# Turning x1 by a diagonal of its inverse root, two x tiles ahead of the vector, and modulation sums by transposes

### What does this kernel compute?

```
mod = silu(c) @ ada_w + ada_b
sh1, sc1, gt1, sh2, sc2, gt2 = split(mod, 6)
h = rms_norm(x, norm_mix_g) * (1 + sc1) + sh1
y = retention(h, w_in, w_out)        # q, k, v, g; decayed causal scores; gated, normed heads
x = x + (1 + gt1) * y
h = rms_norm(x, norm_mlp_g) * (1 + sc2) + sh2
x = x + (1 + gt2) * (square(relu(h @ w1)) @ w2)
return rms_norm(x, final_norm_g)
```

### What was edited?

Four edits. The vector of constants is issued by SyncE after the first two x tiles instead of before them. The sums over the four modulation groups come from two transposes and one reduction on VectorE (`turn_mod1`), instead of two products with `quad_first`; the rows of `quad_rows` are made later. The high and low parts of the first two MLP units are made ahead of x1, and the low part of the third after gain and shift on VectorE. And x1 is not scaled and transposed, but multiplied as it is by a diagonal matrix that holds the inverse root (`diag`), its first chunk in a bank of its own.

```diff
@@ -248,7 +249,7 @@
 
         late_rows = sb("late_rows", [P, 2 * QUARTER])
         bias_rows = sb("bias_rows", [P, 2 * QUARTER])
-        quad_first = sb("quad_first", [P, 1])
+        mod1_cols = sb("mod1_cols", [P, 2, KT])
         cond_cols = sb("cond_cols", [P, KT, QUAD])
         vecs = sb("vecs", [P, N_VEC])
         cond = sb("cond", [P, KT])
...
@@ -318,7 +320,7 @@
         V_BANKS = [0, 1, 7, 6]
         Z_BANKS = [5, 2, 3, 4]
         SC2_BANK, SH2_BANK = 7, 4
-        H2_BANKS = [7, 6]
+        H2_BANKS = [3, 7, 7, 7, 6, 6, 6, 6]
         HID_BANKS = [(0, 1), (3, 4)]
         HID_T_BANKS = [5, 2]
         Y2_BANKS = [7, 6]
@@ -376,8 +378,9 @@
 
         @block.sync
         def _(sp):
-            sp.dma_start(vecs[:, :], vec).then_inc(consts_in, 16)
             for p, unit in enumerate(STREAM):
+                if p == 2:
+                    sp.dma_start(vecs[:, :], vec).then_inc(consts_in, 16)
                 if unit == ("w", W_Q):
                     sp.dma_start(trig_own[:, :, :, :], trig_own_d).then_inc(trig_own_in, 16)
                 if unit == ("w", W_K23):
@@ -651,15 +654,10 @@
             weights_hi(W_OUT + 7, VT - 7)
 
 
+            weights_hi(W_MLP, 2)
             for n in range(2):
                 act.wait_ge(x1_made, n + 1)
                 act.activation(x1n[:, half(n)], x1[:, half(n)], ACT.Square, accum_out=x_sq[:, 0, n:n + 1]).then_inc(x1_squared, 1)
-                if n == 0:
-                    weights_hi(W_MLP, 1)
-            weights_hi(W_MLP + 1, 1)
-            for n in range(2):
-                act.wait_ge(x1_scale, 1)
-                act.activation(x1n[:, half(n)], x1[:, half(n)], ACT.Copy, scale=x_sq[:, 0, 3:4]).then_inc(x1n_made, 1)
             weights_hi(W_MLP + 2, 1)
             act.wait_ge(mods2_done, 3)
             def h2_high(j):
@@ -669,8 +667,8 @@
 
             for j in range(4):
                 h2_high(j)
-                act.wait_ge(h2_turned, 2)
-                act.activation(h2_whole[:, chunk(4 + j)], bank[H2_BANKS[1]][:, chunk(j)], ACT.Identity,
+                act.wait_ge(h2_turned, 3)
+                act.activation(h2_whole[:, chunk(4 + j)], bank[H2_BANKS[4 + j]][:, chunk(j)], ACT.Identity,
                                scale=gains[:, 1, 4 + j:5 + j], bias=shifts[:, 1, 4 + j:5 + j]).then_inc(h2_made[1], 1)
             for j in range(4, KT):
                 h2_high(j)
@@ -743,15 +741,11 @@
             for i, c in enumerate((C_GMIX, C_GMLP)):
                 last = v.tensor_scalar(gain32[:, i, :], vecs[:, c:c + KT], float(D) ** 0.5, None, ALU.mult)
             last.then_inc(vec_done, 1)
-            v.reduce_sum(quad_first[:, :], ident[:, 0:P:QUAD], axis=mybir.AxisListType.X)
             dve.wait_ge(setup_done, 1)
             dve.wait_ge(cond_done, 1)
             for k in range(KT):
                 last = v.tensor_scalar(cond_cols[:, k, :], ones[:, 0:QUAD], cond[:, k:k + 1], None, ALU.mult)
             last.then_inc(cond_cols_done, 1)
-            for g in range(GROUPS):
-                last = v.tensor_scalar(quad_rows[:, g, :], ones[:, :], ident[:, g * QUAD:g * QUAD + 1], None, ALU.mult)
-            last.then_inc(quads_done, 1)
 
             def read_x(i):
 
@@ -778,11 +772,13 @@
 
                 if kt == 0:
                     dve.wait_ge(vec_done, 1)
+                dve.wait_ge(mod1_turned, kt + 1)
+                v.reduce_sum(mod1_cols[:, :, kt], mod1_sum(kt).rearrange("p (m g q) -> p m g q", m=2, q=QUAD)[:, :, :, 0],
+                             axis=mybir.AxisListType.X).then_inc(mod1_summed, 1)
                 dve.wait_ge(mod1_summed, kt + 1)
-                sums = mod1_sum(kt)
-                v.scalar_tensor_tensor(gains[:, 0, kt:kt + 1], sums[:, 0:1], bias1[:, 0, kt:kt + 1], gain32[:, 0, kt:kt + 1],
+                v.scalar_tensor_tensor(gains[:, 0, kt:kt + 1], mod1_cols[:, 0, kt:kt + 1], bias1[:, 0, kt:kt + 1], gain32[:, 0, kt:kt + 1],
                                        ALU.add, ALU.mult)
-                v.tensor_tensor(shifts[:, 0, kt:kt + 1], sums[:, 1:2], adab[SH1][:, kt:kt + 1], ALU.add).then_inc(mods1_done, 1)
+                v.tensor_tensor(shifts[:, 0, kt:kt + 1], mod1_cols[:, 1, kt:kt + 1], adab[SH1][:, kt:kt + 1], ALU.add).then_inc(mods1_done, 1)
 
             scale_x(0)
             scale_x(1)
@@ -818,6 +814,9 @@
             for part in range(2):
                 h_low(2, part)
             mods1(3)
+            for g in range(GROUPS):
+                last = v.tensor_scalar(quad_rows[:, g, :], ones[:, :], ident[:, g * QUAD:g * QUAD + 1], None, ALU.mult)
+            last.then_inc(quads_done, 1)
             for kt in range(3, KT):
                 for part in range(2):
                     make_h(kt, part)
@@ -1006,6 +1005,7 @@
             dve.wait_ge(mods2_done, 1)
             v.tensor_tensor(gains[:, 1, :], gains[:, 1, :], gain32[:, 1, :], ALU.mult).then_inc(mods2_done, 1)
             weights_lo(W_OUT + 7, VT - 7)
+            weights_lo(W_MLP, 2)
 
 
             dve.wait_ge(row_read, 1)
@@ -1025,24 +1025,25 @@
                     .then_inc(sum_sem, 1)
 
             row_rms(0, x1_squared, x1_sum)
-            weights_lo(W_MLP, 1)
 
             dve.wait_ge(mod_cols_done, 2)
             v.tensor_tensor(shifts[:, 1, :], bank[SH2_BANK][:, 0:KT], adab[SH2], ALU.add).then_inc(mods2_done, 1)
-            weights_lo(W_MLP + 1, 2)
+            dve.wait_ge(x1_scale, 1)
+            v.tensor_scalar(diag[:, :], ident[:, :], x_sq[:, 0, 3:4], None, ALU.mult).then_inc(diag_made, 1)
 
             dve.wait_ge(mods2_done, 3)
-            dve.wait_ge(h2_turned, 1)
 
             def h2_low(j):
                 dve.wait_ge(h2_hi, j + 1)
                 low(h2t[:, 1, j, :], h2_whole[:, chunk(j)], h2t[:, 0, j, :]).then_inc(h2_read, 1)
 
             for j in range(4):
-                v.tensor_scalar(h2_whole[:, chunk(j)], bank[H2_BANKS[0]][:, chunk(j)], gains[:, 1, j:j + 1],
+                dve.wait_ge(h2_turned, 1 if j == 0 else 2)
+                v.tensor_scalar(h2_whole[:, chunk(j)], bank[H2_BANKS[j]][:, chunk(j)], gains[:, 1, j:j + 1],
                                 shifts[:, 1, j:j + 1], ALU.mult, ALU.add).then_inc(h2_made[0], 1)
                 if j:
                     h2_low(j - 1)
+            weights_lo(W_MLP + 2, 1)
             for j in range(3, KT):
                 h2_low(j)
 
@@ -1128,12 +1129,12 @@
                                   start=i == 0, stop=i == 1)
                     last.then_inc(mod1_acc, 1)
 
-            def mod1_cols(kt):
+            def turn_mod1(kt):
 
                 pe.wait_ge(mod1_read, kt + 1)
                 for m in range(2):
-                    last = mm(mod1_sum(kt)[:, m:m + 1], mod1_rows[:, kt, chunk(m)], quad_first[:, :], start=True, stop=True)
-                last.then_inc(mod1_summed, 1)
+                    last = nc.tensor.transpose(mod1_sum(kt)[:, chunk(m)], mod1_rows[:, kt, chunk(m)], ident[:, :])
+                last.then_inc(mod1_turned, 1)
 
             def late_mods(batch):
 
...
@@ -1187,7 +1188,7 @@
             wait_h(0, 1)
             pe.wait_ge(xt_raw[1], TT)
             first_keys(0, LATE[:1])
-            mod1_cols(2)
+            turn_mod1(2)
             first_keys(0, LATE[1:])
             wait_h(1, 1)
             first_keys(1, LATE)
...
@@ -1363,11 +1364,11 @@
             mod_row(gt2_sum, (5, 2))
 
 
-            for n in range(2):
-                pe.wait_ge(x1n_made, n + 1)
-                for i in range(4):
-                    last = nc.tensor.transpose(bank[H2_BANKS[n]][:, chunk(i)], x1n[:, chunk(4 * n + i)], ident[:, :])
-                last.then_inc(h2_turned, 1)
+            pe.wait_ge(diag_made, 1)
+            for j in range(KT):
+                last = mm(bank[H2_BANKS[j]][:, chunk(j % 4)], x1[:, chunk(j)], diag[:, :], start=True, stop=True)
+                if j in (0, 3, 7):
+                    last.then_inc(h2_turned, 1)
 
             def turn_hidden(b):
                 for n in range(2):
```

More of the change, by code:

```diff
@@ L221, in build @@
                 rowsum = sb("rowsum", [P, HALF], into=first)
-                sb("rowsum_pad", [P, HALF], into=first)
+                diag = sb("diag", [P, P], into=first)
+                sb("rowsum_pad", [P, HALF - P], into=first)
                 gt2_sum = sb("gt2_sum", [P, D], into=first)
@@ L281, in build @@
         cond_cols_done, quads_done = sem("cond_cols_done"), sem("quads_done")
-        mod1_acc, mod1_read, mod1_summed, mods1_done = sem("mod1_acc"), sem("mod1_read"), sem("mod1_summed"), sem("mods1_done")
+        mod1_acc, mod1_read, mod1_turned = sem("mod1_acc"), sem("mod1_read"), sem("mod1_turned")
+        mod1_summed, mods1_done = sem("mod1_summed"), sem("mods1_done")
         mod_added, late_acc, late_made, bias_in = sem("mod_added"), sem("late_acc"), sem("late_made"), sem("bias_in")
@@ L295, in build @@
         y_gated, x1_made, x1_squared, x1_sum, x1_scale = sem("y_gated"), sem("x1_made"), sem("x1_squared"), sem("x1_sum"), sem("x1_scale")
```

(8 more changed lines are left out.)

### What did one profiled run look like?

The page is one execution under the profiler, slowest core; times in us unless marked ns, Lnnn a source line. Parts: engine busy times, 40 slices in busy tenths (PEclk is TensorE's granted clock), DMA queues, the critical chain, the costliest instruction groups (busy, mean ns, idle before and its releaser), DMA issues.

```text
span 399.3 us, 5060 instructions; the slowest of 8 cores (393.4 to 399.3 us)
## 1 busy us (share of the span) xinstructions
PE 365.0 (91%) x1886; PEld 291.8 (73%) x1886; DVE 280.6 (70%) x380; ACT 213.3 (53%) x307; POOL 37.9 (9%) x48
## 2 busy tenths in 40 slices
PE   0777999997999999999999999989969999999993
PEld 0555767775768888889888887767847888888882
DVE  2566353692204589965799639988868989888874
ACT  2575142530001265857541239878359998797952
POOL 0321000065112240000000000011010000000000
PEclk9999899999999999999999999999998999999998
DMA  7999849157997059999999955699999999999901
GB/s 180 345 339 334 265 131 250 66 157 222 292 285 256 4 191 302 338 333 337 306 291 332 344 201 160 225 291 328 333 343 338 325 317 340 342 334 321 314 9 53
DMA packets 29058, 104.53 MB, mean 262 GB/s; under 512 B 3493, under 2 KB 3625, under 8 KB 28906
## 3 DMA queue, kind: packets, MB, share of 16 engines
q1 hardware_dynamic: 28522, 102.83, 79.7%
q0 software_dynamic: 368, 1.31, 1.0%
q10 hardware_dynamic: 144, 0.07, 0.1%
HBM read 103.67 MB, written 0.52 MB: 261 GB/s over the span
## 4 chain that ended last, share of the span: by engine, by line
PE 47%; issue 27%; DVE 15%; DMA 6%; ACT 3%; POOL 1%; SPq 0%; POOLq 0%; DVEq 0%; ACTq 0%
PE bank L1092 13%; PE bank L1094 12%; PE bank L1093 12%; DVE wsplit L722 7%; DMA stage<-mod_in 4%; PE bank L1302 4%; DMA stage<-xtok_in 2%; PE bank L1127 2%; PE bank L1116 1%; DVE bank L959 1%; DVE ut L722 1%; DVE z L978 1%; ACT wsplit L484 1%; ACT xt L512 1%; DVE zt L722 1%
## 5 line engine op out<-in xcount | busy, mean ns | idle before, releaser
L484 ACT ACTIVATE wsplit<-stage 128x1024 fp32r<-128x1024 f32 x61 | 63.3, 1061 | 78.1 <-PE bank L1094 44.1
L722 DVE TENSOR_TENSOR wsplit<-stage,wsplit 128x1024 fp32r<-128x1024 f32 x61 | 75.5, 1277 | 17.2 <-ACT wsplit L484 17.0
L1092 PE MATMUL bank<-xt,wsplit 128*128 128x512 f32 x128 | 52.7, 412 | 3.7 <-DVE xt L722 2.2
L1094 PE MATMUL bank<-xt,wsplit 128*128 128x512 f32 x128 | 50.6, 395 | 0.0
L1093 PE MATMUL bank<-xt,wsplit 128*128 128x512 f32 x128 | 50.6, 395 | 0.0
L722 DVE TENSOR_TENSOR wsplit<-mlp_stage,wsplit 128x1024 fp32r<-128x1024 f32 x32 | 37.4, 1220 | 6.3 <-ACT wsplit L484 6.2
L1092 PEld LDWEIGHTS bank<-xt,wsplit 128*128 128x128 f32 x128 | 24.4, 190 | 13.1 <-issue 3.7
L484 ACT ACTIVATE wsplit<-mlp_stage 128x1024 fp32r<-128x1024 f32 x32 | 31.7, 1059 | 0.0
L1094 PEld LDWEIGHTS bank<-xt,wsplit 128*128 128x128 f32 x128 | 24.4, 191 | 5.5
L1092 PE MATMUL bank<-wsplit,h2t 128*128 128x512 f32 x64 | 26.0, 406 | 2.6 <-DVE h2t L722 2.6
L1093 PEld LDWEIGHTS bank<-xt,wsplit 128*128 128x128 f32 x128 | 24.5, 191 | 4.6
(11 more groups left out here) (177 smaller groups left out, 738.2 us busy)
## 6 DMA issues: line engine op xcount, KB each, us to landing
stage<-weights_in SPq DMA_DIRECT2D x61, 512.0 KB, 10.1
mlp_stage<-weights_in SPq DMA_DIRECT2D x32, 512.0 KB, 13.1
stage<-mod_in SPq DMA_DIRECT2D x31, 512.0 KB, 8.6
rows_stage<-weights_in SPq DMA_DIRECT2D x15, 512.0 KB, 12.3
stage<-xtok_in SPq DMA_DIRECT2D x11, 512.0 KB, 10.4
zt_stage<-weights_in SPq DMA_DIRECT2D x8, 512.0 KB, 9.4
keys_stage<-mod_in SPq DMA_DIRECT2D x7, 512.0 KB, 11.6
x_stage<-weights_in SPq DMA_DIRECT2D x7, 512.0 KB, 9.9
```

The lines of the kernel that those rows point to most:

```text
L484: act.activation(split_part(s, 0), staged_unit(p), ACT.Copy).then_inc(hi_made, 1)
L722: return v.tensor_tensor(into, value, high.bitcast(F32), ALU.subtract)
L1092: mm(into, stationary(0), moving(0), start=start, stop=False)
L1094: return mm(into, stationary(1), moving(0), start=False, stop=stop)
```

### How long did it take before?

| what | value |
|---|---|
| time, median of 3 runs | 400.41 us (400.24 to 401.23) |
| the profiled execution's own time | 401.2 us |
| its span, slowest core (core 1) | 399.3 us (all cores 393.4 to 399.3) |
| busy: PE, DVE, ACT, POOL | 365.0, 280.6, 213.3, 37.9 us |
| PE busy from 296 to 304 us, granted clock there | 5.22 us, 0.79 |
| PE, DVE, ACT busy from 304 to 330 us | 26.00, 24.32, 25.15 us |
| PE busy from 330 to 390 us | 60.00 us |
| PE busy from 41 to 75 us | 34.00 us |
| moved by DMA | 104.53 MB, mean 262 GB/s |
| inverse root of a tile at the start (L434, POOL) | 0.57 us each |
| transposes of x1n (L1369, PE), eight | 1.27 us, from 296.17 |
| fourth MLP unit: low parts of units four to six, its first product | 3.50 us from 303.44, 305.85 |
| second and first half of y read by DVE (L1018) | 291.43, 288.77 |
| group sums of one modulation step (L1135, PE), in the chain | 0.34 us |
| eight transposes of half-tiles at the start (L1116, PE) | 1.04 to 1.10 us |

### Faster or slower?

Run time went down by 0.53%.

| | before | after |
|---|---|---|
| time, median | 400.33 us (400.01 to 401.23, 4 runs) | 398.41 us (397.97 to 398.68, 4 runs) |
| ratio, 95% interval | | 0.9947 (0.9929 to 0.9966) |
| spans of the cores, profiled execution | 393.4 to 399.3 us | 388.2 to 396.7 us |
| busy: PE, DVE, ACT, POOL | 365.0, 280.6, 213.3, 37.9 us | 363.1, 282.4, 211.6, 37.2 us |

The kernel became 1.9 us faster; 398.0 was forecast. Timed a second time, in a later session and with nine runs, the same change measured 0.9918 (0.9887 to 0.9948) against before, which is 3.3 us of 401.24. The two intervals overlap.

A forecast was written before the change was run, and what follows sets the result against it. The prediction took the gap between mixer and MLP as the only one on the path that sets the end, with the start counted as nothing: 400.4 - 2.4 = 398.0 us, range 396.9 to 399.5 us.

The forecast's parts named there:

- The path: Between mixer and MLP: the only gap on the path that sets the end; TensorE busy behind it, so gains are kept.
- The moved splits: Two weight splits ahead of x1: VectorE reads the first half of y about 1.3 us later, the second as before.
- The shorter root: Inverse root on GpSimd after x1: 0.57 us instead of 1.47 with VectorE idle, 0.9 us saved.
- The turns: Eight full f32 products with the diagonal before the MLP: 0.22 us each, 1.8 us together, against 1.3 for the transposes.
- The fourth unit: Fourth MLP unit's split on ScalarE: starts at 300.8 to 301.8 instead of 302.35 us; TensorE gains 1.8 to 2.8, term 2.4.
- The start: First x tiles: late vector moves core 0's first square from 5.57 to about 8.1 us; transfers set this stretch, counted as nothing.

### Why was the prediction right, and which term was mis-sized?

The main cause of the gain is the order of the splits on VectorE and ScalarE between x1 and the MLP. With only that order changed, and x1 scaled and transposed as before, the time from the second half of x1 to the second half of x2 (the stretch) fell from 101.15 to 97.5 us (one execution, its eight cores within 0.2 us), as much as with the whole change (97.6). The whole kernel with only the edits around x1 measured 0.9905 (0.9875 to 0.9935) of before. What the change of order on VectorE and that on ScalarE are worth each is not separated.

Times from the second half of x1, one core of each kernel (us), show how:

| | before | diagonal alone | splits alone | whole change |
|---|---|---|---|---|
| inverse root on GpSimd takes | 1.47 | 1.47 | 0.56 | 0.56 |
| first turn of x1 on TensorE | 4.01 | 3.57 | 3.10 | 2.66 |
| first MLP product | 7.89 | 6.89 | 5.19 | 4.52 |
| ScalarE starts the fourth MLP unit | 10.19 | 9.18 | 7.49 | 7.54 |
| first product of the fourth unit | 13.69 | 11.65 | 9.94 | 10.00 |
| second half of x2 | 101.15 | 99.25 | 97.54 | 97.59 |

**The path.** The prediction took the wait between x1 and the MLP as the only gap on the path, with TensorE full behind it, so that a gain is kept. Right: after the fourth unit all three new kernels keep what they have, to 0.2 us over the 88 us that follow. On core 4 after, TensorE is busy for 26.00 of 26.00 us and 60.00 of 60.00 us in the two windows from 304 to 390. The moved splits were said to delay VectorE's reading of the first half of y by about 1.3 us and to leave the second: after, the two readings start 1.62 us apart (290.85 and 292.47, core 4) instead of 2.66 (288.77 and 291.43), so the first moved by about 1.0 us.

**The shorter root.** It was said to fall from 1.47 to 0.57 us once VectorE is idle. It took 0.56 us with the splits moved, and 1.47 us with only the diagonal, where VectorE again subtracts two tiles in SBUF during the root. ScalarE isn't the cause: it split a unit during the short root of the whole change too (1.04 us from 294.56, the root from 294.94). The Trainium skill, "GPSIMD Engine Reference", section 1 "Specifications", says that GpSimd's interfaces to SBUF are shared with VectorE, with contention when VectorE has two inputs in SBUF; the traces agree.

**VectorE free at the turns.** Before, VectorE read the turned x1 only 2.7 us behind the first transpose, because the low part of the third MLP unit stood in front: VectorE waited 1.57 us for the high part, which ScalarE made behind the scalings, and then took 1.23 us, from 297.72. With that low part behind gain and shift it read 0.8 us behind the first transpose. With the order alone the first MLP product came 2.7 us earlier (5.19 against 7.89); 0.9 of it is the root, and the rest, 1.8 us, goes with this reading, which moved 1.9 us closer to the transposes and which the prediction did not price by itself.

**The turns.** Full products with the diagonal were put at 1.8 us against 1.3 for the transposes; they took 2.05 us (16 passes). The first MLP product was placed at 296.8 to 297.5, 4.6 to 5.3 us behind x1; it came at 4.52.

**The fourth unit: the term that was mis-sized.** The prediction named the right brake, the split of the fourth MLP unit behind all of h2, the input of the MLP, on ScalarE, and a wait in front of its product. That wait is there (0.83 us). But it had ScalarE begin that split only 0.5 to 1.5 us earlier, and from it took 2.4 us as the gain (the 1.2 us of slack and the 0.5 to 1.5 us add up to 1.7 to 2.7, not to the 1.8 to 2.8 that it gave). ScalarE began 2.65 us earlier (7.54 against 10.19), the fourth unit's product came 3.7 us earlier, and the stretch gained 3.55 us. Taken at whole durations, ScalarE's eight steps of 0.30 and 0.45 us for the first four chunks would need 0.75 us a pair; the trace shows a pair every 0.55 us.

**The clock, which the sum left out.** Before, from 300.56 to 303.54 us, MLP products started 0.43 us apart instead of 0.23, and the granted clock was 0.79 over 296 to 304 us, a mean of the full 2.4 GHz and of 1.2 GHz; TensorE had been idle for 1.3 us, had made the transposes in 1.3 us, and had been idle for 2.6 us just before. Seven such steps cost 1.4 us. That is also why the fourth unit did not wait before: at full speed its product would have come about 4.2 us behind the first, at 12.1 us from x1 (an estimate from the 18 products of the kernel with only the diagonal), ahead of its low part (12.45); it came at 13.69. This slack of 1.2 us was all used up after. With TensorE idle for at most 1.3 us before the first product, the three new kernels kept a granted clock of 1.00 from 296 to 304 us on all eight cores. Before, core 1:

```profile
296.00:304.00 8.00, 5.22 (x18) 3.96 (x19) 5.15 (x15) 6.33 (x17) 0.00 (x0) 0.79 1.00 350
```

The whole change, core 4 (columns: us, then busy us of PE, PEld, DVE, ACT, POOL, then granted clock, share of DMA and GB/s):

```profile
296.00:304.00 8.00, 7.16 (x38) 5.64 (x39) 6.48 (x15) 6.35 (x16) 0.00 (x0) 1.00 1.01 336
```

With only the diagonal core 4 shows this:

```profile
296.00:304.00 8.00, 6.36 (x35) 5.12 (x35) 6.73 (x16) 5.47 (x15) 0.00 (x0) 1.00 1.00 332
```

The Trainium skill, "TensorE: Matmul & The Clock Gate", Part 1, says that a gate sets this clock to half or to full by how busy TensorE has been recently; the trace agrees, 0.79 before against 1.00 after.

**What the diagonal is worth.** Alone it gives 1.9 us. On top of the moved splits it gives nothing in the stretch: the first MLP product comes 0.67 us earlier, and the fourth unit comes no earlier, because ScalarE waits 0.68 us for all eight turns before its first gain and shift and starts the fourth unit's split at 7.54 against 7.49 us.

**The start.** It was counted as nothing. The late vector moved the first square about as said (8.69 us on core 0, about 8.1 forecast). The reason given for its costing nothing failed: the third square was to wait for its tile until 11.70 as before, but on core 0 it started at 13.45, and with only the vector late it came 1.4 us later on the mean of the cores. The delay faded behind that, to 0.9 us at the fifth square and 0.4 us at the last low part of h near 76 us. Alone the late vector measured 1.0013 (0.9992 to 1.0033), and the whole change 398.04 us with the vector first against 397.95. The group sums by transposes were never run alone. Together with the late vector and without the edits around x1 they measured 1.0032 (1.0003 to 1.0061); the whole change was 0.6 us above the edits around x1 alone in the medians, within the intervals. So the start may cost 1 us or somewhat more on the slowest core; how much is not settled.

**Why 398.4 and not 396.8.** The 3.5 us that every core gained between x1 and x2 would have made 396.8 of 400.3; the first measurement kept 1.9. In the profile the slowest core had come to x1 1.05 us later than before. That goes with the wait for the late modulation weights near 90 us and a lower granted clock beside it: in the profile after, core 0 waited for nothing and reached x1 at 284.6 us, core 1 waited 3.4 us, had a granted clock of 0.80 to 0.85 from 90 to 110 us, and reached it at 292.8. The five cores whose granted clock was below 1.00 there reached x1 at 290.3 to 293.2 us, the other three at 284.6 to 287.1. In the later session the same change gave 3.3 us. The forecast of 2.4 us lies between the two, with the stretch taken too small and the slowest core's part taken as zero. That 398.0 fell so near 398.4 is in part luck: the two errors offset each other.

**What stays open: the spread of the cores.** The slowest core lies 3.9 to 4.2 us above the mean of the cores in the whole change (timed twice), in the start's edits alone and in the whole change with the vector first (2.8 us in an earlier timing of three runs), and 2.3 to 2.9 us above it in before, with the late vector alone and with the edits around x1 alone. The first group sums the modulation groups by transposes, the second does not. The profiles show the same: the cores reach x1 7.3 to 10.5 us apart in the five with the transposed sums and 2.4 to 5.9 us apart in the six without, and the granted clock falls below 1.00 between 90 and 110 us on 16 of 40 cores with them and on 4 of 48 without. One pair of kernels differs only by these sums and the later making of `quad_rows`: the whole change with the vector first against the edits around x1 alone. With them the mean of the cores was lower (391.9 against 393.0 us) and the slowest core no lower (396.2 against 395.4), so the cores that gain are not the ones that set the time. Which of the two edits does it, and how it leads to the waits and the lower clock, was not run.

### What carries over to other kernels?

When a short chain is the only gap, look at what stands in the in-order queues of the two helper engines behind it: moving work that is ready early ahead of the chain took away a slower root, a late reader and a drop of TensorE's clock at once, and was worth more than the shorter chain itself. Two remedies for one gap don't add: find the next thing that binds (here the fourth unit's split) before pricing the second. And where each core waits for transfers of its own, judge an edit by the slowest core over many runs, not by one stretch or the mean.

### What did the runs show of the hardware?

- A GpSimd power of one element per partition took 1.47 us while VectorE subtracted two SBUF tiles of 128x1024, and 0.56 us while VectorE was idle, also with ScalarE busy.
- A product of a f32 128x128 chunk with a f32 diagonal took two passes at 0.128 us (2.05 us for 16), a transpose one pass at 0.16 us in the run of eight (1.27 us).
- A vector of 36 KB issued behind two tiles of 512 KB was there at 7.2 to 9.2 us on the eight cores, instead of 3.0 to 3.6 us when it went first: here a small transfer waited for the large ones ahead of it.
